# A chain of three small networks' blocks: the heads of linear attention interleaved product by product, and three mixed parts split earlier

### What does this kernel compute?

```
q, k, v, g, gk_low, s5_u, rg_x, rg_gate = split(rmsnorm(x, attn_norm) @ w_in)
y_gla = gla_mixer(q, k, v, g, gk_low, ...)
y_s5 = rmsnorm(s5_mixer(s5_u, ...), s5_norm)
y_rg = rmsnorm(rglru_mixer(rg_x, rg_gate, ...), rg_norm)
x = x + concatenate([y_gla, y_s5, y_rg]) @ w_out

# gla_mixer: 4 heads, 64 keys and 128 values each, 16 chunks of 64 tokens
scores = where(causal, (qc * exp(bc - b_mid)) @ (kc * exp(b_mid - bc)).T, 0)
kv = (kc * exp(b_last - bc)).T @ vc
S_prev = scan of S = exp(b_last) * S + kv over the chunks
o = scores @ vc + (qc * exp(bc)) @ S_prev
o = rmsnorm(o, norm_g) * silu(g)
```

### What does the change do?

Three things are changed, all in the order of work; the arithmetic is the same.

1. Scores and output products alternate between the two heads of the pair, product by product, instead of all of head 0 and then all of head 1. Both bank pairs are claimed at the start and there is one end event for both heads ("scores", "out"), for which the masked copies and the squares now wait. The masked operand of both heads must be there before the first output product.
2. PE's list becomes: scores(1), kv(1), out(0), sum(0,0), sum(0,1), out(1), s5_sum, rg_sum, sum(1,0), sum(1,1).
3. The split of the mixed parts is cut in pieces. ACT splits the first output weight tile and the parts 4, 5 and 0 behind the RG root and ahead of the squares of the second pair, the parts 1, 6 and 7 behind the roots of the second pair, and 2 and 3 at the end. DVE splits the weight tile and 4, 5, 0 behind the RG norm and ahead of the second pair's norm, and the other five behind it. No operation is added or left out.

```diff
--- before.py
+++ after.py
@@ -1700,13 +1700,15 @@
 
         def pe_gla_scores(t):
             pe.wait_ge(*gla_dve.by(t, "ke"))
-            for hh, bank in enumerate(SCORE_BANK[t]):
-                r64 = slice(64 * hh, 64 * hh + 64)
+            for bank in SCORE_BANK[t]:
                 claim_wide(bank)
-                for m in range(NT):
+            for m in range(NT):
+                for hh, bank in enumerate(SCORE_BANK[t]):
+                    r64 = slice(64 * hh, 64 * hh + 64)
                     last = mm(ps[:, bank + m // 4, (m % 4) * P:(m % 4 + 1) * P], ke[t][r64, m * P:(m + 1) * P],
                               qe[t][r64, m * P:(m + 1) * P])
-                last.then_inc(*gla_pe.done(t, "scores", hh))
+            last.then_inc(*gla_pe.done(t, "scores"))
+            for hh, bank in enumerate(SCORE_BANK[t]):
                 free_wide(bank, gla_dve.by(t, "masked", hh))
 
         def pe_gla_turn(t):
@@ -1732,21 +1734,26 @@
                 free_wide(bank, gla_dve.by(t, "state", N_CHUNK - 2))
             last.then_inc(*gla_pe.done(t, "kv"))
 
-        def pe_gla_out(t, hh):
-            head, b, r64 = 2 * t + hh, OUT_BANK[hh], slice(64 * hh, 64 * hh + 64)
-            pe.wait_ge(*gla_dve.by(t, "masked", hh))
+        def pe_gla_out(t):
+
+            pe.wait_ge(*gla_dve.by(t, "masked", 1))
             pe.wait_ge(*gla_dve.by(t, "state", N_CHUNK - 2))
-            claim_wide(b)
+            for b in OUT_BANK:
+                claim_wide(b)
             for m in range(NT):
                 c0 = (m % 4) * P
-                mm(ps[:, b + m // 4, c0:c0 + P], v_tok[:, m, head * GLA_DV:(head + 1) * GLA_DV],
-                   gla_sm[t][:, hh, m * P:(m + 1) * P], True, False)
+                for hh, b in enumerate(OUT_BANK):
+                    head = 2 * t + hh
+                    mm(ps[:, b + m // 4, c0:c0 + P], v_tok[:, m, head * GLA_DV:(head + 1) * GLA_DV],
+                       gla_sm[t][:, hh, m * P:(m + 1) * P], True, False)
                 for c in range(2):
-                    n = 2 * m + c
-                    last = mm(ps[:, b + m // 4, c0 + c * GLA_C:c0 + (c + 1) * GLA_C], state_of(t, n)[r64, :],
-                              qb[t][r64, n * GLA_C:(n + 1) * GLA_C], False, c == 1)
-            last.then_inc(*gla_pe.done(t, "out", hh))
-            free_wide(b, gla_dve.by(t, "normed", hh))
+                    for hh, b in enumerate(OUT_BANK):
+                        n, r64 = 2 * m + c, slice(64 * hh, 64 * hh + 64)
+                        last = mm(ps[:, b + m // 4, c0 + c * GLA_C:c0 + (c + 1) * GLA_C], state_of(t, n)[r64, :],
+                                  qb[t][r64, n * GLA_C:(n + 1) * GLA_C], False, c == 1)
+            last.then_inc(*gla_pe.done(t, "out"))
+            for hh, b in enumerate(OUT_BANK):
+                free_wide(b, gla_dve.by(t, "normed", hh))
 
         def pe_gla_sum(t, hh):
             bank = SUM_BANK[hh]
@@ -1784,7 +1791,7 @@
             fn(kl_tok[t][:, :], wide(TURN_BANK[t]), ACT.Copy).then_inc(*gla_act.done(t, "kl_tok"))
 
         def act_gla_square(t, hh):
-            act.wait_ge(*gla_pe.by(t, "out", hh))
+            act.wait_ge(*gla_pe.by(t, "out"))
             if t:
                 act.wait_ge(*(rg_dve.by("y", 1) if hh else gla_dve.by(t, "qb")))
             fn(norm_sq[t][hh][:, :], wide(OUT_BANK[hh]), ACT.Square).then_inc(*gla_act.done(t, "sq", hh))
@@ -1831,7 +1838,7 @@
             mask = gla_mask[:, :].bitcast(U32).rearrange("p (o c) -> p o c", o=1).to_broadcast([P, NT, P])
             blocks = lambda a: a.rearrange("p (m c) -> p m c", c=P)
             for hh in range(2):
-                dve.wait_ge(*gla_pe.by(t, "scores", hh))
+                dve.wait_ge(*gla_pe.by(t, "scores"))
                 dve.e.copy_predicated(blocks(gla_sm[t][:, hh, :]), mask, blocks(wide(SCORE_BANK[t][hh]))).then_inc(
                     *gla_dve.done(t, "masked", hh))
 
@@ -2232,6 +2239,41 @@
                 stt(ys[t][:, :], ys[t][:, :], v2("s5_norm", neg2)[:, t:t + 1], u[:, 0, :], ALU.mult,
                     ALU.mult).then_inc(*s5_dve.done("out", t))
 
+        def out2_tile(t):
+            return tile_at[("out2", 0)] + t
+
+
+        OUT2_K = (4, 5, 0, 1, 6, 7, 2, 3)
+        OUT2_HI = {4: gla_pe.by(0, "out"), 5: gla_pe.by(1, "turned"), 6: gla_pe.by(1, "kv"), 7: gla_pe.by(1, "scores")}
+        OUT2_LO = {1: gla_pe.by(1, "out"), 6: gla_pe.by(1, "out"), 7: gla_pe.by(1, "out")}
+
+        def part_mixed(k):
+
+            return gla_dve.by(k // 2, "y", k % 2) if k < 4 else (s5_dve.by("out", k - 4) if k < 6 else rg_dve.by("out", k - 6))
+
+        def mixed_part(k):
+            return y[:, k, :] if k < 4 else (ys[k - 4] if k < 6 else yr[k - 6])[:, :]
+
+        def act_mixed(ks):
+            for k in ks:
+                if k == OUT2_K[0]:
+                    act.wait_ge(*rg_dve.by("y", 1))
+                    act_tile(out2_tile(0))
+                act.wait_ge(*part_mixed(k))
+                if k < 4:
+                    act.wait_ge(*gla_dve.by(0, "y", 1))
+                else:
+                    act.wait_ge(*OUT2_HI[k])
+                fn(g3[0][:, k, :], mixed_part(k), ACT.Copy).then_inc(*g_hi_done.done(2, k))
+
+        def dve_mixed(ks):
+            for k in ks:
+                if k == OUT2_K[0]:
+                    dve_tile(out2_tile(0))
+                dve.wait_ge(*g_hi_done.by(2, k))
+                dve.wait_ge(*(OUT2_LO[k] if k in OUT2_LO else gla_pe.by(0, "out")))
+                tt(g3[1][:, k, :], mixed_part(k), g3[0][:, k, :].bitcast(F32), ALU.subtract).then_inc(*g_parted.done(2, k))
+
         def pe_mixers():
             pe_gla_scores(0)
             pe_gla_turn(0)
@@ -2240,15 +2282,13 @@
             pe_s5_glu()
             pe_gla_turn(1)
             pe_gla_scores(1)
-            pe_gla_out(0, 0)
             pe_gla_kv(1)
-            pe_gla_out(0, 1)
+            pe_gla_out(0)
             pe_gla_sum(0, 0)
             pe_gla_sum(0, 1)
+            pe_gla_out(1)
             pe_s5_sum()
             pe_rg_sum()
-            pe_gla_out(1, 0)
-            pe_gla_out(1, 1)
             pe_gla_sum(1, 0)
             pe_gla_sum(1, 1)
 
@@ -2272,10 +2312,12 @@
             act_s5_norm()
             act_rg_squares()
             act_rg_norm()
+            act_mixed(OUT2_K[:3])
             act_gla_square(1, 0)
             act_gla_square(1, 1)
             act_gla_root(1, 0)
             act_gla_root(1, 1)
+            act_mixed(OUT2_K[3:6])
 
         def dve_mixers():
             dve_gla_shifts(0)
@@ -2296,23 +2338,9 @@
             dve_gla_out(0)
             dve_s5_norm()
             dve_rg_norm()
+            dve_mixed(OUT2_K[:3])
             dve_gla_out(1)
 
...
         def sp_out2():
             sp.wait_ge(*g_parted.by(2, 2))
@@ -2335,15 +2363,7 @@
             pe_sum(3, DT - 1)
 
         def act_out2():
-            act.wait_ge(*rg_dve.by("y", 1))
-            act_tile(out2_tile(0))
-            for k in OUT2_K:
-                act.wait_ge(*part_mixed(k))
-                if k < 4:
-                    act.wait_ge(*gla_dve.by(0, "y", 1))
-                else:
-                    act.wait_ge(*OUT2_HI[k])
-                fn(g3[0][:, k, :], mixed_part(k), ACT.Copy).then_inc(*g_hi_done.done(2, k))
+            act_mixed(OUT2_K[6:])
             for t in range(DT):
                 if t + 1 < DT:
                     act_tile(out2_tile(t + 1))
@@ -2352,11 +2372,7 @@
             act_square(3, DT - 1)
 
         def dve_out2():
-            dve_tile(out2_tile(0))
-            for k in OUT2_K:
-                dve.wait_ge(*g_hi_done.by(2, k))
-                dve.wait_ge(*(OUT2_LO[k] if k in OUT2_LO else gla_pe.by(0, "out", 1)))
-                tt(g3[1][:, k, :], mixed_part(k), g3[0][:, k, :].bitcast(F32), ALU.subtract).then_inc(*g_parted.done(2, k))
+            dve_mixed(OUT2_K[3:])
             for t in range(DT):
                 if t + 1 < DT:
                     dve_tile(out2_tile(t + 1))
```

### What does the profiler show before the change?

The page is one execution under the profiler, slowest core; times in us unless marked ns, Lnnn a source line. Parts: engine busy times, 40 slices in busy tenths (PEclk is TensorE's granted clock), DMA queues, the critical chain, the costliest instruction groups (busy, mean ns, idle before and its releaser), DMA issues.

```text
span 3296.9 us, 39618 instructions
## 1 busy us (share of the span) xinstructions
PE 3098.6 (94%) x16496; PEld 2590.3 (79%) x16496; DVE 1736.0 (53%) x2555; ACT 1145.7 (35%) x2003; POOL 388.1 (12%) x330
## 2 busy tenths in 40 slices
PE   5999999899998999998999997999988999999996
PEld 3998877788976988877798875776666888887885
DVE  7124367767665133577757535998644233333344
ACT  2222467653313112557653313133322111112232
POOL 0042023420000160025310000000000000000000
PEclk8999999999999999998999998998689999999998
DMA  5111100000242111100000221010022111112112
GB/s 228 47 45 48 51 30 1 1 1 14 98 160 72 50 47 39 51 20 1 1 14 3 80 78 41 30 47 22 1 109 65 52 51 45 50 46 83 49 45 74
DMA packets 50706, 163.85 MB, mean 50 GB/s; under 512 B 8272, under 2 KB 11872, under 8 KB 48480
## 3 DMA queue, kind: packets, MB, share of 16 engines
q1 hardware_dynamic: 50528, 161.33, 14.5%
HBM read 144.53 MB, written 16.78 MB: 49 GB/s over the span
## 4 chain that ended last, share of the span: by engine, by line
PE 79%; DVE 9%; ACT 8%; issue 2%; DMA 1%; POOL 1%; SPq 0%; DVEq 0%; ACTq 0%; POOLq 0%
PE ps L357 73%; PE ps L372 6%; ACT e L375 3%; DVE at_nm L941 2%; ACT pt L375 1%; DMA wa<-ada 1%; DVE acc_mod L384 1%; DVE x L384 0%; DVE na_s L934 0%; ACT na_k L375 0%; DMA w_raw<-w_out 0%; ACT stk L375 0%; DVE na_q L384 0%; DVE na_kl L384 0%; DVE g_lo L378 0%
## 5 line engine op out<-in xcount | busy, mean ns | idle before, releaser
L375 ACT ACTIVATE w_hi<-w_raw 128x1024 fp32r<-128x1024 f32 (+3 forms) x155 | 150.5, 971 | 847.5 <-PE ps L357 817.8
L378 DVE TENSOR_TENSOR w_lo<-w_raw,w_hi 128x1024 fp32r<-128x1024 f32 (+3 forms) x155 | 176.4, 1139 | 434.4 <-ACT w_hi L375 434.2
L375 ACT ACTIVATE e<-ps,at_nm 128x1024 f32<-128x1024 f32 x224 | 249.5, 1114 | 353.2 <-DVE at_nm L941 332.3
L357 PE MATMUL ps<-h_hi,w_hi 128*128 128x512 f32 x1040 | 329.2, 398 | 45.4 <-DVE h_lo L378 23.2
L357 PE MATMUL ps<-w_hi,h_hi 128*128 128x512 f32 (+3 forms) x1024 | 356.8, 348 | 2.5 <-ACT lat_sq L375 1.7
L357 PE MATMUL ps<-w_lo,h_hi 128*128 128x512 f32 (+3 forms) x1024 | 354.1, 346 | 0.0
L357 PE MATMUL ps<-w_hi,h_lo 128*128 128x512 f32 (+3 forms) x1024 | 354.0, 346 | 0.0
L941 DVE TENSOR_REDUCE at_nm<-ps 128x1 f32<-128x1024 f32 x224 | 268.4, 1216 | 133.7 <-PE ps L357 132.7
L357 PE MATMUL ps<-h_lo,w_hi 128*128 128x512 f32 x1040 | 323.3, 392 | 0.0
L357 PE MATMUL ps<-h_hi,w_lo 128*128 128x512 f32 x1040 | 322.6, 391 | 0.0
L357 PE MATMUL ps<-stk,stk 96*128 96x512 f32 x832 | 255.0, 425 | 20.9 <-ACT stk L375 14.2
(11 more groups left out here) (352 smaller groups left out, 5217.2 us busy)
## 6 DMA issues: line engine op xcount, KB each, us to landing
wa<-ada SPq DMA_DIRECT2D x16, 1536.0 KB, 7.3
w_raw<-w_up SPq DMA_DIRECT2D x44, 512.0 KB, 3.5
w_raw<-w_out SPq DMA_DIRECT2D x24, 512.0 KB, 4.3
x_all<-x SPq DMA_DIRECT2D x24, 512.0 KB, 2.9
wd<-w_down SPq DMA_DIRECT2D x44, 256.0 KB, 2.6
na_bias<-na_bias SPq DMA_DIRECT2D x12, 768.0 KB, 4.2
x<-xT SPq DMA_DIRECT2D x16, 512.0 KB, 7.9
w_raw<-w_g SPq DMA_DIRECT2D x16, 512.0 KB, 3.5
```

The source lines that it names most:

```text
L357: return pe.e.matmul(out, lhsT, rhs, start=start, stop=stop)
L375: return act.e.activation(out, in_, func, **kw)
L378: return dve.e.tensor_tensor(out, a, b, op)
```

### What were the times without the change?

| | us |
|---|---|
| median of 3 runs | 3295.47 |
| lowest and highest | 3295.36, 3298.41 |
| profiled execution, own time | 3298.65 |
| profiled execution, span | 3296.9 |
| mean granted clock of PE | 0.956 of 2.4 GHz |

### Faster or slower?

New time over old: 0.9984, so close to no change.

| | us |
|---|---|
| changed kernel, median of 20 runs | 3293.72 |
| kernel before, median of 20 runs beside it | 3297.49 |
| ratio, with its 95% interval | 0.9984 (0.9976 to 0.9991) |
| profiled execution of the changed kernel, span | 3294.0 |

The ratio is a gain of 5.3 us (3 to 8); the medians are 3.8 apart. The forecast was no shift, with a range of 3285 to 3304.

The account below looks back on a forecast made before the run. PE is busy 94%; the stage ends on the chain last y, DVE splits, residual queue, weight DMA, split and square. Terms -2.5, -7.0, +14.1 and -4.6 sum to 0.0, giving 3295.5 us, range 3285 to 3304.

Parts of the forecast that it names:

- (a): Scores, heads side by side at twice the rate: scores(0) 2.6 us, scores(1) 1.8; clock behind them 0.5 either way.
- (b): New wait before kv(1) for the masked copies: PE idles 2.7 us, clock falls to 0.50, kv(1) takes 6.2.
- case A: Clock stays at 1.00 over the idle before kv(1): 12.5 us less, 3283.0; chance 0.13.
- (c): Output blocks of both heads: 2.2 us each at clock 0.50, eight in 17.5; out(0) ends 9.5 us earlier.
- Case B: The 64-row products of an output block do not run side by side: +18.3 us, 3313.8; chance 0.08.
- Case C: In each block head 1's products lag one slot, 0.22 us, behind head 0's: 3299.3; chance 0.10.
- (d): Squares of both heads wait for out(0)'s end, 1.2 us exposed; DVE's norm then works 11.3 us, until 2361.0.
- (e): S5 and RG sums wait behind out(1), before which PE stands from 2349.3 to 2361.0; RG's Ln and Exp end at 2395.1.
- case D: Gates, S5 sum and PE's first tile run cold for longer: up to +3 us, 3298.5; chance 0.03.
- Case E: PE does not wait for the norm ahead of out(1): 11.7 us less, 3283.8; chance 0.04.
- (g): DVE's four early splits are free beside ACT's and PE's work, else cost 4.6 us; last y 4.6 later.
- (h): Behind the last y, DVE has four splits before SP's release instead of eight operations: 4.6 us less.

Follow-up runs that it names:

- The undone: Changed kernel with only scores(0) back to head after head: 3299.8 us, ratio 1.0003 to the kernel before.
- the single edit: Kernel before the change with only scores(0) alternating between its heads: 3294.0 us, ratio 0.9984 to the kernel before.

### Why was the prediction wrong, step by step?

The step that failed is in (a), the term for the clock behind scores(0): "The gates and S5 products behind run at changing clock; I give that 0.5 us either way". Scores(0), transposes and kl_tok came as walked; kv(0) starts 5.59 us after scores(0), 5.7 forecast. But kv(0) took 3.34 for the 6.2 assumed and the gates 3.70 for some 5.6. Of these 4.8 us about 1.8 went into waits: 0.70 for the second masked copy, 0.13 more for ACT ahead of the S5 products, and 1.0 more ahead of scores(1). I had missed this last one too: both banks are claimed at the start, and bank 0 is free only once ACT has copied kl_tok (idle 1.33, where before it was 0.33); the kernel before with scores(0) alternating has scores(1) at 22.50 and not 23.50. The remaining 3 us stayed. I had priced side by side work only by its own length and taken the clock of before for what follows. The undone and the single edit show that this is caused by scores(0). What the runs showed in place of the 0.5 us is 3.2 us of lead at scores(1).

(a) for scores(1): 1.8 us, as forecast.

(b) The idle is 2.64 (2.7), kv(1) 5.88 (6.2), and the clock fell, so case A did not come. How early it falls in kv(1) is luck: 4.24 to 5.88 us in the profiles with both heads side by side.

(c) 2.20 a block, 17.6 for eight, as forecast. Case B (3.1 a block) is out. Case C, which followed the Trainium skill, "TensorE: Matmul & The Clock Gate", Part 3, "The mechanism", would have made the block 2.4; all blocks measure 2.18 to 2.21, so the lag of one slot that I worked out from that rule did not come here.

(d) Exposed square 1.22 us (1.2), DVE's norm at 58.65 us after scores(0) (62.5, earlier by the 3.2 and by kv(1)), and 11.4 until out(1) starts.

(e) The hole is 12.00 us (11.7). The S5 sum took 4.90 us, and the gates ran at full clock, so the longer cold stretches of case D did not come either. S5 Ln 22.5 us after the start of out(1) (23.0), RG Ln 8.6 later (8.9). That the sums' move gives the gain back is shown by the run with the sums first. Put back, they gain 20 us and not only the hole, since out(1) then runs at 1.00. Case E did not come.

(f) Square(1,0) stands behind four splits, 3.8 us, and sum(1,0) at 108.3 us (112.8).

(g) DVE ended its split at 2405.30 and began the last heads at 2405.33. The root was there at 2405.30, so the cover was exact in this run; with the sums first it was short by 1.6.

(h) SP comes 4.56 after the last y (4.6), as forecast. Behind it 1.1 us were gained that I had not in the sum: 17.43 for 18.5. In the ten profiles other than that of before the way from SP to PE's sum is 17.2 to 18.1, so the row of before, 18.5, from which I took the term, is the longest of the eleven. Why is open; no run tested it.

The sum, corrected: forecast 154.46, less 3.2 (clock), less 1.3 (0.7 for kv(1) with the change of tile behind it, 0.6 for the rest of (c) to (f)), less 1.1 (behind SP's release), is 148.86. Case by case the other mechanisms came as named; the clock behind scores(0) was left out. Two sums near 14 us each stood against each other, 14.1 gained and 14.1 lost, so that a single term of 3 us could decide the direction. That the forecast came so near in time is owed to this balance as well as to the steps.

### What carries over to other kernels?

When products are made denser, price what the clock does behind them as well as their own length; here that was 3 us, more than half of the result. An engine's list that puts a claim of banks ahead of independent work can give away the whole gain, here 20 us: look for what stands behind each wait, and try the independent work in front of it. Blocks of products that keep the clock once they have it should not be entered from idle: here that is 1.23 us a block for 2.20.

### What was not expected of the hardware?

The granted clock went with whether the products of the two 64-row groups ran side by side or one group after the other. In scores(0), behind an idle of 3.16 us, they were followed by 1.00 in kv(0) in eight profiles of eight (3.34 us); head after head they were followed by 0.50 in three of three (6.3 us). The output blocks of both heads held 1.00 where they began at 1.00 (1.23 us a block, with the sums first and with out(0) ahead), while the blocks of one head lost it on the way: 1.00 us a block at 2319.86 and 1.77 at 2326.46. Begun at 0.50, neither kind won it back: 2.20 us a block to the end for both heads, 1.77 for one.
